# Experts' weights loaded in pairs of slots: 2 MB with runs of 16 KB for 1 MB with runs of 8 KB

### Which function is being tuned?

```python
def hierarchical_moe(x, rg_w, rg_b, re_w, re_b, w_up, w_down):
    ...
    def expert_chunk(args):
        xc, e = args
        gate, up = jnp.split(jnp.matmul(xc, w_up[e]), 2, axis=-1)
        return jnp.matmul(jax.nn.silu(gate) * up, w_down[e])

    y_rows = lax.map(expert_chunk, (rows.reshape(n_chunks, ROW_CHUNK, d), chunk_expert))
    y = y_rows.reshape(-1, d)[dest] * weights[order][:, None].astype(h.dtype)
    out = jnp.zeros((t, d), h.dtype).at[tok].add(y)
    return out.reshape(b, s, d)

def first_block(x, ...):
    for layer in range(DEPTH):
        ...
        x = layer_norm(DEEPNORM_ALPHA * x + mix, ln_mix_g[layer], ln_mix_b[layer])
        ffn = hierarchical_moe(x, router_group_w[layer], ..., expert_w_up[layer], expert_w_down[layer])
        x = layer_norm(DEEPNORM_ALPHA * x + ffn, ln_ffn_g[layer], ln_ffn_b[layer])
    return x
```

### Which lines change?

The experts' weights are laid out in HBM so that 512 rows, not 256, make one block: each partition's run is 16 KB, and a load is 2 MB. An expert then has two loads for `w_up` and one for `w_down`. A load takes two neighbouring slots (a pair: even number and the next one), chosen as the pair whose later last use is the oldest; SyncE waits for the last use of both. TensorE works on a load in two halves and reports it used after the second. The slot in `R` is no longer lent, since it has no neighbour. All other loads stay 1 MB in single slots of the ring. The path for overflowing tokens reads the new layout.

```diff
--- before.py
+++ after.py
@@ -187,7 +187,7 @@
 
         def once_free(name, n):
 
-            return nc.alloc_sbuf_tensor_at(name, [P, n, RW], F32, offset=nc.sbuf_base - 4 * n * RW)
+            return nc.alloc_sbuf_tensor_at(name, [P, n * RW], F32, offset=nc.sbuf_base - 4 * n * RW)
 
         signals = []
 
@@ -203,7 +203,7 @@
         XH, XL = XHL[:, 0, :, :], XHL[:, 1, :, :]
         R = sb("R", [P, NT, D])
         GB = sb("GB", [P, 2, D])
-        ring = sb("ring", [P, NRING, RW])
+        ring = sb("ring", [P, NRING * RW])
         whi = sb("whi", [P, NB, PC], F32R)
         wlo = sb("wlo", [P, NB, PC], F32R)
         w_slots = once_free("w_slots", 4)
@@ -235,11 +235,16 @@
         pool_done = signal("pool_done")
         w_hi = signal("w_hi")
         w_lo = signal("w_lo")
-        slots = ([ring[:, i, :] for i in range(NRING)]
-                 + [arena[:, a:a + RW] for a in (SPARE_AT, SPARE_AT + RW)]
-                 + [R.rearrange("p a b -> p (a b)")]
-                 + [w_slots[:, i, :] for i in range(4)] + [product_slots[:, i, :] for i in range(2)] + [xhl_slots[:, i, :] for i in range(2)])
-        IN_ARENA, IN_R, IN_W, IN_PRODUCT, IN_XHL = NRING, NRING + 2, NRING + 3, NRING + 7, NRING + 9
+
+        places = ([(ring, i * RW) for i in range(NRING)] + [(arena, SPARE_AT), (arena, SPARE_AT + RW)]
+                  + [(w_slots, i * RW) for i in range(4)] + [(product_slots, i * RW) for i in range(2)] + [(xhl_slots, i * RW) for i in range(2)])
+        slots = [tile[:, at:at + RW] for tile, at in places]
+        IN_ARENA, IN_W, IN_PRODUCT, IN_XHL = NRING, NRING + 2, NRING + 6, NRING + 8
+
+        def pair(i):
+            tile, at = places[i]
+            return tile[:, at:at + 2 * RW]
+
         ring_in = [signal(f"ring_in{i}") for i in range(len(slots))]
         x_in, ident_in, taps_in = signal("x_in"), signal("ident_in"), signal("taps_in")
         rest_in, params_in, tables_in = signal("rest_in"), signal("params_in"), signal("tables_in")
@@ -282,11 +287,11 @@
             first_expert.append(len(loads))
             for e in range(NE + 1):
                 if e < NE:
-                    blocks(I["expert_w_up"][layer, e], 0, 4, split=False, list_=expert)
+                    blocks(I["expert_w_up"][layer, e], 0, 2, split=False, list_=expert)
                 if e == OVERFLOW_AFTER + 1:
                     overflow_at[len(loads)] = layer
                 if e:
-                    blocks(I["expert_w_down"][layer, e - 1], 0, 2, split=False, list_=expert)
+                    blocks(I["expert_w_down"][layer, e - 1], 0, 1, split=False, list_=expert)
 
         overflow_at = {}
 
@@ -335,15 +340,21 @@
             if n in first_expert:
                 L = first_expert.index(n)
                 for i in range(NRING, len(slots)):
-                    order = n - 4.5 if i < IN_R else n - 0.7 if IN_W <= i < IN_XHL else n - 0.6 if i == IN_R else n - 0.5
+                    order = n - 4.5 if i < IN_W else n - 0.7 if i < IN_XHL else n - 0.5
                     last_use[i] = (order, ("borrowed", L))
-            i = min((i for i in last_use if i < NRING or n in expert), key=lambda i: last_use[i][0])
+            if n in expert:
+                i = min((i for i in last_use if i % 2 == 0), key=lambda i: max(last_use[i][0], last_use[i + 1][0]))
+                taken = (i, i + 1)
+            else:
+                i = min((i for i in last_use if i < NRING), key=lambda i: last_use[i][0])
+                taken = (i,)
             slot_of.append(i)
-            in_slot_before.append(last_use[i][1])
-            last_use[i] = (n, n)
-            if i >= IN_W:
-                filled_once[L, i] = n
-                del last_use[i]
+            in_slot_before.append([last_use[u][1] for u in taken])
+            for u in taken:
+                last_use[u] = (n, n)
+                if i >= IN_W:
+                    filled_once[L, u] = n
+                    del last_use[u]
 
         class Feed:
 
@@ -390,10 +401,10 @@
 
         def next_expert_load(pe, feed):
 
-            n = expert[feed.expert]
+            n, half = expert[feed.expert // 2], feed.expert % 2
             feed.expert += 1
             pe.wait_ge(*ring_in[slot_of[n]]["load", n])
-            return slots[slot_of[n]].rearrange("p (c n) -> p c n", c=2), n
+            return pair(slot_of[n])[:, half * RW:half * RW + RW].rearrange("p (c n) -> p c n", c=2), [("used", n)] if half else []
 
         feed_pe, feed_act, feed_dve = [None], [None], [None]
 
@@ -966,13 +977,13 @@
 
             def up(e_, half):
                 for q in range(2 * half, 2 * half + 2):
-                    w, n = next_expert_load(pe, feed_pe[0])
+                    w, used = next_expert_load(pe, feed_pe[0])
                     if q == 0:
                         pe.wait_ge(*vec_done[L, "xe", e_])
                         pe.wait_ge(*(act_done[L, "usb", e_ - 1] if e_ else vec_done[L, "logits"]))
                     for c in range(2):
                         m = four_columns(pe, ups, xe[e_ % 2][:, c, WIN * q:WIN * q + WIN], w[:, c, :], q == 0 and c == 0, q == 3 and c == 1)
-                    m.then_inc(*mm_done.up(("used", n), (L, "up", e_)))
+                    m.then_inc(*mm_done.up(*used, (L, "up", e_)))
 
             def turn(e_):
                 pe.wait_ge(*act_done[L, "usb", e_])
@@ -987,14 +998,14 @@
             def down(e_):
                 pe.wait_ge(*vec_done[L, "h", e_])
                 for q in range(2):
-                    w, n = next_expert_load(pe, feed_pe[0])
+                    w, used = next_expert_load(pe, feed_pe[0])
                     if q == 0:
                         pe.wait_ge(*vec_done[(L, "y", e_ - 1) if e_ else (L, "size")])
                         if e_ == 2:
                             pe.wait_ge(*vec_done[L, "cx"])
                     for c in range(2):
                         m = four_columns(pe, yps, hT[e_ % 2][:, c, WIN * q:WIN * q + WIN], w[:, c, :], q == 0 and c == 0, q == 1 and c == 1)
-                    m.then_inc(*mm_done.up(("used", n), (L, "down", e_)))
+                    m.then_inc(*mm_done.up(*used, (L, "down", e_)))
 
             def scatter(e_):
                 pe.wait_ge(*vec_done[L, "y", e_])
@@ -1352,8 +1363,8 @@
                             sp.wait_ge(*o["pe"][k - 1, DC + 3])
                         r = sp.value_load(oi[0:1, k:k + 1], min_val=0, max_val=NE - 1)
                         w, at = (I["expert_w_up"][L], c) if c < DC else (I["expert_w_down"][L], c - DC)
-                        half = slice(D * (at % 2), D * (at % 2) + D)
-                        sp.dma_start(wov, w[bass.ds(r, 1), at // 2, :, half].rearrange("o p n -> p (o n)")).then_inc(*o["dma"].landed((k, c)))
+                        half = slice(D * (at % 4), D * (at % 4) + D)
+                        sp.dma_start(wov, w[bass.ds(r, 1), at // 4, :, half].rearrange("o p n -> p (o n)")).then_inc(*o["dma"].landed((k, c)))
 
 
         A = Area(arena, AW)
@@ -2281,28 +2292,27 @@
             for n, parts in enumerate(loads):
                 if n in overflow_at:
                     overflow_sync(sp, overflow_at[n])
-                i, m = slot_of[n], in_slot_before[n]
-                if isinstance(m, tuple):
-                    stage = ("conv", "stick")[m[1]]
-                    if i >= IN_XHL:
-                        sp.wait_ge(*mm_done[(m[1], "logits"), "both"])
-                    elif i >= IN_W:
-                        sp.wait_ge(*mm_done["piece", segment_ends[m[1]] - 1])
-                    elif i == IN_R:
-                        sp.wait_ge(*vec_done[f"ln moe{m[1]}", "all"])
-                    elif stage == "conv":
-                        sp.wait_ge(*tables_in["tables"])
-                        sp.wait_ge(*mm_done["bias", 2])
-                    else:
-                        sp.wait_ge(*mm_done["stick", "later", 7, 1])
-                elif m in whole:
-                    sp.wait_ge(*mm_done["nsa", "hidden", whole.index(m)])
-                elif m in last_piece:
-                    sp.wait_ge(*w_lo[last_piece[m]])
-                elif m is not None:
-                    sp.wait_ge(*mm_done["used", m])
+                i = slot_of[n]
+                for m in in_slot_before[n]:
+                    if isinstance(m, tuple):
+                        stage = ("conv", "stick")[m[1]]
+                        if i >= IN_XHL:
+                            sp.wait_ge(*mm_done[(m[1], "logits"), "both"])
+                        elif i >= IN_W:
+                            sp.wait_ge(*mm_done["piece", segment_ends[m[1]] - 1])
+                        elif stage == "conv":
+                            sp.wait_ge(*tables_in["tables"])
+                            sp.wait_ge(*mm_done["bias", 2])
+                        else:
+                            sp.wait_ge(*mm_done["stick", "later", 7, 1])
+                    elif m in whole:
+                        sp.wait_ge(*mm_done["nsa", "hidden", whole.index(m)])
```

(20 more changed lines are left out.)

### Where does the old version spend its time?

How to read it: one execution, slowest core, us unless ns; L and a number is a source line. 1 busy time by engine, 2 the same in 40 slices (tenths; PEclk the granted TensorE clock), 3 DMA queues, 4 the chain that set the end, 5 groups by cost and what they waited for, 6 DMA issues and landing times.

```text
span 2077.2 us, 35002 instructions
## 1 busy us (share of the span) xinstructions
PE 1690.8 (81%) x14842; PEld 1208.0 (58%) x14842; DVE 794.5 (38%) x1684; ACT 635.1 (31%) x1182; POOL 38.7 (2%) x68
## 2 busy tenths in 40 slices
PE   7979777677777988777667775988998798989997
PEld 7955333333337764333333334868997687589995
DVE  5953101111115563210111105665555545755555
ACT  4431001000013541100000103564444444744443
POOL 0000000000000000000000000010000100100000
PEclk9879888888888998988888877999999897999999
DMA  8287999999995358999999996544554542245550
GB/s 295 82 319 308 418 419 419 416 419 418 419 419 188 116 203 323 416 419 419 416 419 419 418 420 223 195 126 156 186 185 159 148 174 76 52 162 183 184 182 26
DMA packets 84839, 568.04 MB, mean 273 GB/s; under 512 B 9439, under 2 KB 13791, under 8 KB 18079
## 3 DMA queue, kind: packets, MB, share of 16 engines
q1 hardware_dynamic: 79888, 549.63, 67.2%
q0 software_dynamic: 4784, 16.04, 3.0%
HBM read 564.54 MB, written 1.10 MB: 272 GB/s over the span
## 4 chain that ended last, share of the span: by engine, by line
PE 54%; DMA 34%; DVE 7%; ACT 4%; issue 2%; POOL 0%; DVEq 0%; SPq 0%; ACTq 0%; POOLq 0%
DMA ring<-in_expert_w_down 21%; PE ps L427 12%; DMA ring<-in_expert_w_up 10%; PE ps L928 6%; PE ps L448 6%; PE ps L449 6%; PE ps L450 6%; PE ps L471 6%; PE ps L912 2%; PE ps L493 1%; PE ps L935 1%; DMA ring<-in_w_in_ab 1%; DMA ring<-in_odd_w_qk 1%; ACT whi L376 1%; DVE wlo L382 1%
## 5 line engine op out<-in xcount | busy, mean ns | idle before, releaser
L382 DVE TENSOR_TENSOR wlo<-ring,whi 128x1024 fp32r<-128x1024 f32 x272 | 330.9, 1224 | 330.9 <-ACT whi L376 330.6
L928 PE MATMUL ps<-ring,arena 128*32 128x256 f32 x3904 | 300.3, 437 | 144.7 <-DMA ring<-in_expert_w_down 53.0
L376 ACT ACTIVATE whi<-ring 128x1024 fp32r<-128x1024 f32 x272 | 286.6, 1058 | 379.2 <-PE ps L450 202.6
L448 PE MATMUL ps<-XHL,wlo 128*128 128x256 f32 x1024 | 295.3, 288 | 18.9 <-DVE arena L1990 7.9
L449 PE MATMUL ps<-XHL,whi 128*128 128x256 f32 x1024 | 293.5, 287 | 0.0
L450 PE MATMUL ps<-XHL,whi 128*128 128x256 f32 x1024 | 293.3, 286 | 0.0
L928 PEld LDWEIGHTS ps<-ring,arena 128*32 128x32 f32 x3904 | 121.4, 121 | 291.5 <-issue 97.3
L448 PEld LDWEIGHTS ps<-XHL,wlo 128*128 128x128 f32 x1024 | 200.4, 196 | 21.8 <-issue 10.8
L1291 DVE COPY arena<-ps 128x256 f32<-128x256 f32 x64 | 27.1, 424 | 468.3 <-PE ps L928 468.3
L449 PEld LDWEIGHTS ps<-XHL,whi 128*128 128x128 f32 x1024 | 200.4, 196 | 0.8
L450 PEld LDWEIGHTS ps<-XHL,whi 128*128 128x128 f32 x1024 | 200.3, 196 | 0.0
(11 more groups left out here) (327 smaller groups left out, 1945.1 us busy)
## 6 DMA issues: line engine op xcount, KB each, us to landing
ring<-in_expert_w_up SPq DMA_DIRECT2D x148, 1024.0 KB, 20.4
ring<-in_expert_w_down SPq DMA_DIRECT2D x96, 1024.0 KB, 21.1
arena<-in_expert_w_up SPq DMA_DIRECT2D x60, 1024.0 KB, 20.4
R<-in_expert_w_up SPq DMA_DIRECT2D x38, 1024.0 KB, 20.5
arena<-in_expert_w_down SPq DMA_DIRECT2D x24, 1024.0 KB, 20.5
ring<-in_w_ffn_gate SPq DMA_DIRECT2D x22, 1024.0 KB, 4.8
ring<-in_w_ffn_up SPq DMA_DIRECT2D x22, 1024.0 KB, 4.8
ring<-in_w_ffn_down SPq DMA_DIRECT2D x22, 1024.0 KB, 5.0
```

Of the source, the lines that this page charges most:

```text
L376: act.activation(hi, src, ACT.Copy).then_inc(*w_hi.up(k))
L382: dve.tensor_tensor(lo, src, hi.bitcast(F32), ALU.subtract).then_inc(*w_lo.up(k))
L448: pe.matmul(o, wl[:, c, cs_], XH[:, x, :], start=(x == 0), stop=False)
L928: m = pe.matmul(dst[WIN * j:WIN * j + WIN, :], x, w[:, 256 * j:256 * j + 256], start=first, stop=last)
```

### How fast was the old version?

| | |
|---|---|
| time, median of 3 | 2081.43 us (2079.75 to 2085.46) |
| the profiled execution | 2078.99 us, span 2077.2 us |
| busy: PE / PEld / DVE / ACT / POOL | 81% / 58% / 38% / 31% / 2% of the span |
| read from HBM | 564.54 MB, 272 GB/s over the span |
| chain that ended last | PE 54%, DMA 34% (of it `in_expert_w_down` 21%, `in_expert_w_up` 10%) |
| loads of experts, issue to landing | 20.4 to 21.1 us (median, 1 MB each) |

### Did it help?

New time over old: 0.9973, so close to no change.

The changed kernel takes 2073.7 us (median of 20 runs), the kernel before 2077.3 us (median of 20 runs; a median of 3 of them stands above). The measured ratio is 0.9973 with a 95% interval of 0.9964 to 0.9982: 5.6 us faster, between 3.7 and 7.5 us. The profiled execution took 2073.86 us, its span is 2072.1 us.

A forecast was written before the change was run, and what follows sets the result against it. The prediction took the load queue to bound both expert stages, DMA engines busy throughout at 418 GB/s. From 2081.4 us, minus 15.5 for longer runs, plus 10 lost at the stages' starts, it forecast 2076 us, range 2065 to 2091.

The forecast's parts named there:

- 15.5 us gained by longer runs: Both expert stages, while the load queue is full: runs of 16 KB save 1.9% of 817 us, 15.5 us.
- 10 us lost at the start of the expert stages: Start of each expert stage: less data lies ready and the queue falls behind, 5.0 us per layer, 10 us in all.
- The bound: Both expert stages: the load queue bounds, 16 DMA engines busy throughout at 418 GB/s, TensorE busy about 70% of the time.
- the 817 us in which the queue is full: Expert stages: queue full from about 195 to 612 us and, in the second layer, from 835 to 1235 us.
- The fixed time of a packet: Expert weight loads: of 313.6 ns per 8 KB packet, an estimated 12 ns is fixed, which 16 KB runs halve.
- The 1.9%: Expert weight loads: share of time saved by halving the fixed packet time, 6 of 313.6 ns.
- two loads behind per layer: Start of each expert stage: residual's slot missing and pairs free only once both halves are used, 2 x 2.5 = 5.0 us.
- loads 24 and 25: First expert stage: these go out at about 193.1 us, where the kernel before issues load 26.
- the queue stays full afterwards: Expert stages after their start: four pairs, 20 us of queue, against a use of some 4 us keep it full.
- What sets the end of the stage: End of expert stage: the last down load lands whole, but the projection loads behind it set the chain.

### Why was the prediction right, and which of its steps were not?

The prediction said 2076 us against 2081.4, that is 5.4 us faster: 15.5 us gained by longer runs, 10 us lost at the start of the expert stages. Measured are 5.6 us, 3.7 to 7.5 (0.9973 of the time before, 0.9964 to 0.9982). Both terms had the right sign and about the right size. That the two differences agree to 0.2 us is luck: each term is measured to some 3 us either way, the medians alone give 3.6 us, and the 2081.4 us that the forecast starts from is 4.1 us above the median of 20 runs, 2077.3.

**The main cause.** Two effects of opposite sign. With runs of 16 KB the 16 DMA engines, busy all the time in the steady part of both expert stages, move 424 to 425 GB/s where they moved 418. This goes with the run's length and with nothing else of the change: with the same loads of 2 MB in the same pairs of slots but runs of 8 KB the rate was 418 again and the kernel took 2085.2 us, 9.1 us more than the kernel before; and with the kernel before cut to runs of 4 KB it fell to 408 GB/s and took 19.5 us more. So the longer runs save 14.7 us (11 to 18), and the rest of the change gives 9.1 us back (6.0 to 12.3). As far as the runs resolve it, what gives them back is the slot in the residual tile: with that slot alone left out of the kernel before, it took 8.9 us more.

**The bound was read rightly.** The expert stages are bound by the load queue: the DMA engines are busy throughout (share 1.01) and TensorE waits for loads. Over the 817 us in which the queue is full, 1.4 to 1.7% more rate (424 and 425 GB/s for 418) is 11 to 14 us, beside the 14.7 from the times; with runs of 4 KB, 408 for 418 GB/s is 20 us, and 19.5 were measured. That TensorE was granted more clock in these stages (0.89 and 0.91 of full speed on the mean, for 0.85 and 0.86) was worth nothing that shows: the kernel with pairs and runs of 8 KB had 0.90 and 0.89 and was slower than the kernel before.

**The fixed time of a packet** was put at 12 ns, an estimate that the rows only bounded. The records of the packets gave 315.5 ns for 8 KB, 618.2 for 16 KB and 163.7 for 4 KB, so 12.8 ns from the first two and 11.9 from the first and the third; but records of neighbours overlap, and by the rates a packet less is worth 8 to 10 ns. The 1.9% that the prediction took from it was 1.4 to 1.7% in the rates, and its term of 15.5 us a little large for its own mechanism, though within what the times show. By the records, 8 KB beyond the fixed part take an engine 302.7 ns, which is 27.1 GB/s, or an estimated 433 GB/s for the 16. The Trainium skill, DMA: Bandwidth & Descriptors, section Where 436 GB/s comes from, puts the ceiling of the 16 ports at 435.2 GB/s; the 302.7 ns agree with it within 1%. The most that a run here held over a slice of 52 us is the 427 of the changed kernel.

**The loss had about the right size and the wrong parts.** The prediction counted that the queue falls two loads behind per layer, 5.0 us: one for the slot in the residual tile, and one for pairs that come free only with their second half. Giving up that slot alone, with 1 MB loads in single slots, cost 8.9 us (5.4 to 12.5); the slot and the pairing together cost 9.1 (6.0 to 12.3). The pairing costs 0.2 us by the difference, give or take some 5 by the two intervals, which these runs can't tell from nothing. Both loads are the slot's, since it takes two before the queue runs dry, one while the slots are filled ahead and one at 188 us, and so it is missed twice per stage: the DMA engines stood still 2.2 to 2.6 us longer before the first expert, and 1.8 to 2.8 us longer some 25 us after it, 9.4 us in all. The step that was wrong is the reading of the issue times. The prediction saw that loads 24 and 25 of the stage (counted from 0) would go out at about 193 us, where the kernel before is at load 26, and put one load of this down to the pairs. With eight single slots and no pairs, loads 24 and 25 went out between 192.4 and 193.6 us too. That the queue stays full afterwards held: 424 and 425 GB/s in the steady part.

**What sets the end of the stage** came out otherwise than predicted, and the pairs are neither needed for that nor enough. The prediction held that the projection loads behind the last expert set the chain, so that a last load which lands whole costs nothing. That was so before; in the changed kernel it is not. The chain of waits at the end of the second expert stage, in the changed kernel (columns: start us, us, what):

```profile
1232.55 3.47 PE ps L939 x32
...
1243.92 3.64 PE ps L939 x32
1247.56 0.64 PE ps L933 x2
...
1248.50 1.06 ACT whi L387
1249.56 0.02 issue
1249.58 3.50 DVE wlo L393 x3
1253.08 1.35 DVE nst L583 x4
```

and in the kernel before:

```profile
1234.38 1.13 PE ps L928 x16
1235.51 0.02 issue
1235.53 20.47 DMA ring<-in_w_in_ab
1256.00 0.02 issue
1256.02 1.07 ACT whi L376
1257.09 0.02 issue
1257.11 1.23 DVE wlo L382
1258.34 1.34 DVE nst L572 x4
```

Before, a projection's load lands at 1256.0 us, one piece is split, and the layer norm begins. After, that load is no longer in the chain: TensorE ends the last expert's work, then ScalarE and VectorE split three pieces, 3.50 us, ahead of the layer norm. The load queue was 7.0 us ahead of the kernel before here (it had moved 436 MB of loads that much earlier), and the layer norm began 5.3 us ahead, 1.7 us less. It is tempting to put this down to the last load that lands whole, but the other kernels contradict it. Two rows of the kernel with pairs and runs of 8 KB, and under them four of the one with single slots and none in the residual tile:

```profile
1245.69 17.68 DMA ring<-in_w_in_ab
...
1264.48 1.23 DVE wlo L398
```
```profile
1233.45 18.77 DMA ring<-in_expert_w_down
...
1258.15 3.64 PE ps L927 x32
...
1262.69 1.06 ACT whi L375
...
1263.77 3.50 DVE wlo L381 x3
```

With 2 MB loads in pairs the projection's load set the chain here all the same, and one piece was split; with 1 MB loads in single slots the last expert and three pieces did, with the same block of 32 products (3.64 us). At the end of the first expert stage the changed kernel's chain has the three pieces too, and nothing was lost: the queue was 3.9 us ahead (at 218 MB of loads) and the layer norm began 4.7 us ahead. What decides between the two endings, and what it costs, stays open.

### What carries over to other kernels?

In a stretch where the DMA engines are full, the length of the contiguous run still counts at 4, 8 and 16 KB (408, 418 and 424 to 425 GB/s here), and it is the run that counts, not the size of the load (418 GB/s with loads of 1 MB and of 2 MB). Before giving up a slot of a prefetch ring to get it, count every moment at which the queue stands still for want of a slot: a slot of 1 MB was missed at each of two such moments in each stage, some 2 to 3 us each, and so cost some three fifths of what the longer runs won. When a sum comes out right, its parts may still be wrong; an experiment that undoes one part of the change showed what the total did not.

### What did the runs show of the hardware?

- A packet of 4 KB, 8 KB and 16 KB takes 163.7, 315.5 and 618.2 ns on its engine under full load; the signal at the end of a load takes 9 ns per engine, and halving the number of signals, with runs of 8 KB, changed the rate by nothing that shows (418 GB/s either way).
- The mean granted clock of TensorE in the steady part of the expert stages goes with how the same work is bunched: 0.82 to 0.86 in the three kernels where loads land in 1 MB and it mostly works in groups of 16 products, 0.89 to 0.91 in the two where they land in 2 MB and it works in groups of 32. Since the loads were the bound, no time that shows came of it.
